# Order of logits, outputs and transposes in the selected-key attention of a two-block network

**Profiler page.** The page is one execution under the profiler, slowest core; times in us unless marked ns, Lnnn a source line. Parts: engine busy times, 40 slices in busy tenths (PEclk is TensorE's granted clock), DMA queues, the critical chain, the costliest instruction groups (busy, mean ns, idle before and its releaser), DMA issues.

```text
span 1532.2 us, 19750 instructions
## 1 busy us (share of the span) xinstructions
PE 1511.5 (99%) x7600; PEld 1251.1 (82%) x7600; DVE 695.9 (45%) x1179; ACT 603.7 (39%) x923; POOL 680.7 (44%) x303
## 2 busy tenths in 40 slices
PE   7999999999999999999999999999999999999998
PEld 7877966977888888888888888888878888888887
DVE  3257955382234226656565004640026237355733
ACT  5354255583332326121212124522253443447552
POOL 6323365235555535434344444443432344445332
PEclk9999999999999999999999999999999999999999
DMA  7323312443533332432332224534421322333121
GB/s 236 105 68 110 111 55 58 121 99 92 149 103 85 114 110 70 110 109 83 109 88 104 98 94 56 111 87 109 115 92 43 102 83 83 99 109 109 47 94 55
DMA packets 152646, 148.42 MB, mean 97 GB/s; under 512 B 11088, under 2 KB 121680, under 8 KB 152444
## 3 DMA queue, kind: packets, MB, share of 16 engines
q1 hardware_dynamic: 147780, 139.24, 32.2%
q10 hardware_dynamic: 4792, 8.15, 1.6%
HBM read 137.87 MB, written 3.21 MB: 92 GB/s over the span
## 4 chain that ended last, share of the span: by engine, by line
PE 90%; issue 3%; ACT 2%; POOL 2%; DVE 1%; DMA 1%; SPq 0%; POOLq 0%; ACTq 0%; DVEq 0%
PE banks L841 86%; PE banks L870 2%; POOL w_lo L661 1%; PE banks L1029 1%; DMA sq<-in_c_sq 1%; POOL w_lo L681 1%; PE banks L1491 0%; DMA mem_rows<-in_mem 0%; ACT w_hi L1679 0%; POOL stick_a L722 0%; ACT k L2161 0%; ACT stick_a L1932 0%; ACT h_hi L1759 0%; DVE head_ms L2783 0%; POOL head_rs L804 0%
## 5 line engine op out<-in xcount | busy, mean ns | idle before, releaser
L661 POOL TENSOR_TENSOR w_lo<-raw,w_hi 128x2048 fp32r<-128x2048 f32 x103 | 477.2, 4633 | 580.9 <-ACT w_hi L1679 580.9
L841 PE MATMUL banks<-h_hi,w_hi 128*128 128x512 f32 (+1 forms) x904 | 349.8, 387 | 1.5 <-DVE h_lo L2331 0.8
L841 PE MATMUL banks<-h_hi,w_lo 128*128 128x512 f32 (+1 forms) x904 | 340.5, 377 | 0.0
L841 PE MATMUL banks<-h_lo,w_hi 128*128 128x512 f32 (+1 forms) x904 | 340.3, 376 | 0.0
L1679 ACT ACTIVATE w_hi<-raw 128x2048 fp32r<-128x2048 f32 (+2 forms) x123 | 233.2, 1896 | 206.3 <-PE banks L841 198.1
L841 PEld LDWEIGHTS banks<-h_hi,w_hi 128*128 128x128 f32 x904 | 169.9, 188 | 41.7 <-issue 10.2
L841 PE MATMUL banks<-w_hi,h_hi 128*128 128x512 f32 (+1 forms) x544 | 199.7, 367 | 0.0
L841 PE MATMUL banks<-w_hi,h_lo 128*128 128x512 f32 (+1 forms) x544 | 198.2, 364 | 0.0
L841 PE MATMUL banks<-w_lo,h_hi 128*128 128x512 f32 (+1 forms) x544 | 198.1, 364 | 0.0
L841 PEld LDWEIGHTS banks<-h_hi,w_lo 128*128 128x128 f32 x904 | 169.6, 188 | 32.1
L841 PEld LDWEIGHTS banks<-h_lo,w_hi 128*128 128x128 f32 x904 | 169.9, 188 | 29.1
(11 more groups left out here) (349 smaller groups left out, 2310.8 us busy)
## 6 DMA issues: line engine op xcount, KB each, us to landing
raw<-in_w_in SPq DMA_DIRECT2D x56, 512.0 KB, 4.1
raw<-in_w_ffn_in SPq DMA_DIRECT2D x44, 512.0 KB, 5.0
raw<-in_w_in_a SPq DMA_DIRECT2D x32, 512.0 KB, 5.9
raw<-in_w_ffn_out SPq DMA_DIRECT2D x22, 512.0 KB, 3.6
raw<-in_w_ple_gate SPq DMA_DIRECT2D x16, 512.0 KB, 4.6
raw<-in_w_in_b SPq DMA_DIRECT2D x16, 512.0 KB, 4.7
raw<-in_w_out SPq DMA_DIRECT2D x8, 512.0 KB, 3.6
raw<-in_w_out_a SPq DMA_DIRECT2D x8, 512.0 KB, 4.7
```

Of the source, the lines that this page charges most:

```text
L661: pool.tensor_tensor(slot_of(w_lo, slot), slot_of(raw, slot), slot_of(w_hi, slot).bitcast(F32), ALU.subtract).then_inc(lo_made, 1)
L841: return pe.matmul(out, lhsT, rhs, start=start, stop=stop, **kw)
```

**Timings so far.**

| what | value |
|---|---|
| median of 3 runs | 1532.07 us (1531.41 to 1532.59) |
| the profiled execution's own time | 1533.91 us |
| its span in the profile | 1532.2 us |
| PE, weight loads | busy 1511.5 us (99%), 1251.1 us (82%) |
| DVE, ACT, POOL | busy 45%, 39%, 44% |
| chain of work that ended last | PE 90%, issue 3%, ACT 2%, POOL 2% |
| granted TensorE clock | 0.999 of full speed on average |

**Computes.**

```python
score = jnp.einsum('bqh,bqhk->bqk', iw_b, jax.nn.relu(s))
score = jnp.where(admissible[None], score, -jnp.inf)
_, idx = lax.top_k(score, k_sel)
kg = gather(ak, idx)
vg = gather(av, idx)
logits = jnp.einsum('bqhd,bqkhd->bhqk', aq_b, kg) * HEAD_DIM ** -0.5
bias = rel_bias[rel_bucket(idx - qpos[None, :, None])]
logits = logits + jnp.transpose(bias, (0, 3, 1, 2))
p = jax.nn.softmax(logits, axis=-1)
return jnp.einsum('bhqk,bqkhd->bqhd', p, vg)
```

**Change tried.** L(n + 2) moves from the beginning of step n + 2 to step n + 1, and in the odd steps up to 31 O goes to the front. An odd step s is now O(s - 5), L(s + 1), T(s - 3), P(s), an even one T(s - 3), P(s). L(0) stays in step 0; steps 33 and 35 keep their order, with O(28) and O(30) behind the transposes. No instruction is added or taken away, and the other engines' code is untouched.

```diff
         for step in range(32 + LAG_OUT):
-            if step < 32 and step % 2 == 0:
-                pair_logits(step)
             if step >= 33:
                 first_rows_of_bv(*((0, 3), (3, 6), (6, 8))[step - 33])
+            if step > LAG_OUT and step % 2 == 1 and step < 33:
+                pair_outputs(step - LAG_OUT - 1)
+            if step == 0:
+                pair_logits(0)
+            if step % 2 == 1 and step + 1 < 32:
+                pair_logits(step + 1)
             if 0 <= step - LAG_T < 32:
                 u = U_A + step - LAG_T
                 attn_transposes(u, prob[u % 4], head_and_tile(u - U_A)[1] + 1)
-            if step > LAG_OUT and step % 2 == 1:
+            if step >= 33 and step % 2 == 1:
                 pair_outputs(step - LAG_OUT - 1)
             products_beside(BESIDE_A, step)
```

**Estimate beforehand.** PE's own work was taken to bound the loop. Waits of 1.11 us in the first round and 8.22 in three more, less 1.0 for PE's order, gave +8.3 us, a median of 1540.4 us; range 1533.8 to 1542.5.

**Effect.** Run time stayed within half a per cent, up by 0.41%.

The median goes from 1532.04 us (six runs, 1531.41 to 1532.59) to **1537.83 us** (six runs, 1537.69 to 1539.09), or +5.8 us. The measured ratio is 1.0041, 95% interval 1.0031 to 1.0051, which is 4.7 to 7.8 us. The forecast of 1540.4 had the direction and the places right and was 2.6 us too high. The profiled execution took 1539.09 us, its span is 1537.4 us.

A forecast was written before the change was run, and what follows sets the result against it.

The forecast's parts named there:

- What bounds the kernel: In the loop: PE is busy throughout, 10.00 of 10.00 us, so a step lasts as long as PE's own work.
- Rival D: After the loop: PE's lost time shortens a later wait, taking up 7 of 8.3 us; 1533.4 us, chance 0.15.
- Part 2: Step 19: L(20) waits 1.28 us for `least` of unit 19, bounds 0.9 and 1.6.
- Part 3: Step 21: L(22) waits for `least` of unit 21, 1.46 or 0.33 us; 1.46 taken.
- X: Start of the late L(20), from which the wait of L(22) is counted; 237.14 in the rows of before.
- The choice between POOL first and `norm` first: At X + 3.77: `norm` meets POOL's whole quarter, L(22) waiting 1.46 us, or slips in ahead, 0.33 us.
- Part 4: First round: L(4) waits 0.88 us, L(6) 0.23; L(24), L(26) and O(16) cost nothing; O(14)'s 0.2 lies inside L(20)'s wait.
- Part 1: Order on PE: two old changes of matmul kind go, two new ones come; gain 0.07 a pair, -1.0 us.
- The bound of -3.4: Order on PE: if both new changes of matmul kind are free, 14 moved pairs gain 3.4 us.
- A: The forecast itself: PE waits at L(20), L(22) and their like in the loop, +8.3 us; 1540.4 us, chance 0.45.
- B: Step 21: `norm` goes ahead of POOL's quarter, second wait 0.33 us in three rounds; +4.9, 1537.0 us, chance 0.28.
- C: In the loop: L never waits, only the changes of matmul kind are left; 1531.1 us, chance 0.12.

The follow-up runs named there:

- `w_hi` sooner: Against the changed kernel: ACT makes `w_hi` at the end of steps 0, 8, 16, 24, ahead of the copy of T(14); 1533.95 us, ratio 1.0015.
- the logits alone: Against the kernel before: L(n + 2) goes to step n + 1, odd steps being T, O, L, P; 1532.35 us, ratio 1.0005.
- the outputs alone: Against the kernel before: odd steps are O, T, P, with L at its old place in even steps; 1531.00 us, ratio 0.9995.

**Why the prediction was right, and where its size was off.**

**What bounds the kernel** was read rightly: a wait of PE in the loop reached the end whole. Rival D, that it is paid back later, falls: 1258.2 us behind O(30) in both.

**Part 2, the wait of L(20)**, held in its mechanism and nearly to the digit. Counted from the start of O(12), at 231.59 after and worked out as 230.25, `w_hi` was to start at 2.98 and L(20) at 7.59; they start at 3.01 and 7.61. Against the start of the step, `w_hi` came 0.63 later than before, where the working has 0.60 on this count, or 0.70 with its 0.10 of P to O ahead of the step. The wait was 1.13, with 0.20 at O(14) ahead of it: 1.33 together, against 1.28 with O(14)'s 0.2 inside. The experiments bear out both of its parts, L's sooner start and ACT's later one.

**Part 3, the wait of L(22)**, 1.33 against 1.46. `norm` was to begin at X + 3.77 and began at X + 3.78. The choice between POOL first and `norm` first, left open to a few hundredths, went to POOL: 1.39 us for `norm`. The 0.13 is three small terms: the quarter ended 0.09 sooner, `least` of unit 21 came 0.08 behind its end instead of 0.17, and L(22) wanted to start 0.06 sooner, which makes the wait longer. What the prediction didn't see is that the quarter has no special part in it: with POOL's work earlier the next instruction began where the quarter had begun, as `w_hi` sooner showed.

**Part 4** holds: 0.83 and 0.28, against 0.88 and 0.23; nothing at L(24), L(26) and O(16).

**Part 1 is the step that was mis-sized.** The waits' sum was 9.33 and came to 9.1. The order was taken at a gain of 1.0 us, 0.07 a pair, and gave 2.6, **0.19 a pair**. The rows of PE after show all three terms. P to O costs what was taken: 230.02 to 231.59, 1.57, is 0.11 above the 1.46 of P between two T's. O to L was taken at 0.07 and is free: 231.59 to 232.39 is 0.80, and O x12 ahead of P took 0.81. T x4 was taken as unchanged; behind P it takes 0.36 (234.91 to 235.27), behind L 0.41 (233.03 to 233.44). So 0.24 - 0.11 + 0.05 is 0.18. The 0.05 lies in how was read: T ahead of O, 0.53, stood behind P, and T ahead of P, 0.41, behind L, so the change from T to O cost not 0.12 but 0.17. The working also used two prices for one thing: Part 1 charged O to L 0.07, and Part 2's clock put L(18) directly behind O(12)'s 0.81. The bound of -3.4 held the value; the point in it was chosen too cautiously. A slip in the range does no harm: with both changes of kind at 0.15 the sum of A is 1542.2, not 1542.5.

With the measured 2.6 in place of 1.0, the sum would have been +6.7, and the loop grew by 6.5. The rest, 0.7 us between loop and median, is scatter that the profile can't place; both lie in the interval of 4.7 to 7.8 us.

**The rivals.** A's mechanism is what happened. The time lies nearer to B's 1537.0 than to A's 1540.4, but B's mechanism is refuted by the 1.39 us of `norm`: the larger gain of the order moved A's time there, and only the row tells the two apart. C falls: PE waits at all of the places named.

A pair's order gains 0.15 with the logits alone (2.0 in 14 pairs) and 0.04 with the outputs alone, together the 0.19, and PE's rows of steps 17 and 18 in these two kernels show where. With the logits alone P(17) takes 1.49 instead of 1.58, since L no longer stands behind it, and T(15), now behind P, 0.35 instead of 0.41. With the outputs alone T(14), no longer ahead of O, takes 0.41 instead of 0.53, but P(18), now ahead of O, 1.57 instead of 1.46. No run took the changes of kind one at a time.

**What to carry to other kernels.**

When work is issued sooner, look first at what moves back in the same engine's queue, and follow that to the engines that wait for it: here the logits alone, a step sooner, made 2.7 us of waits, and with O and L ahead of the transposes it was 9.1. A margin in the trace is spent from both ends, by the one that wants to come sooner and by the one that becomes later. And before a wait is put down to one long instruction of another engine, ask what stands behind it in that engine's queue, since moving it may only bring the next one into its place.

**What the hardware showed that was not expected.**

- A plain `norm` that meets POOL is held until one of POOL's instructions is through, and that moment lies ahead of the end that the profile reports. In the loops of the ten traces 65 `norm` of 256 columns took longer than the 0.35 us of the earlier trace rows, from 0.49 to 1.46. Each of them ended 0.14 to 0.16 behind the reported end of a POOL instruction, however early it had come. Seven that came 0.12 to 0.19 ahead of a reported end took 0.35, as if alone. The three with `w_hi` sooner that came 0.08 to 0.09 ahead were too late, and waited for the whole next instruction. In the form with an accumulator `norm` took 0.48 beside POOL.
- The change from O (64 columns of weights) to L (64 rows) costs no more than that from O to P, 0.80 against 0.81 us, while the change from P to either shows some 0.11 or 0.12. Transposes are 0.05 cheaper behind P than behind L.
